# Moving a norm and its squares to a tile's boundary in a two-layer decoder kernel

## Chip, cores and metric

One Trainium2 chip, all 8 cores. The time is in device microseconds of the slowest core. A run gives one time; the kernel before has three of them.

## What is computed

Two layers of a hybrid decoder, for prompt rows and for sample rows. Cut to what matters here:

```python
def _layer(x, c, pos, attend, conv_prev, p):
    mod = jnp.dot(jax.nn.silu(c), p['w_ada']) + p['b_ada']
    sh_a, sc_a, g_a, sh_f, sc_f, g_f = [m[:, None, :] for m in jnp.split(mod, 6, axis=-1)]
    h = _rmsnorm(x, p['g_attn']) * (1 + sc_a) + sh_a
    q, k, v, zu, zv = jnp.split(h @ p['w_in'], IN_SPLITS, axis=-1)
    ...
    a_out = attend(q, k, v, p['sinks'])
    u = jax.nn.gelu(zu)
    vg = _layernorm(jax.nn.gelu(zv).reshape(b, t, GMLP_GROUPS, GMLP_GW), p['ln_g'], p['ln_b'])
    s_out = _spatial_gate(u, vg, p['w_s'], p['b_s'])
    x = x + g_a * (jnp.concatenate([a_out, s_out], axis=-1) @ p['w_out'])
    h = _rmsnorm(x, p['g_ffn']) * (1 + sc_f) + sh_f
    ...
```

The change concerns the first `_rmsnorm` of a layer: the sum of squares over the 1024 features of each row of x, and what follows from it.

## The kernel before

Each core holds its rows of x in SBUF (XT, features on partitions) as 20 columns of 128 rows in the first layer and 19 in the second. A column is a block; two blocks make a tile (ten tiles per layer). A layer is an attention part, which goes block by block, and a feed-forward part in three passes. The first column of a layer has only keys and values.

The order of the work is written out by hand. `flow` (L179 on) makes one list of steps, and each of the five engines walks through it and issues what is its own of a step. So a step's place in the list sets its place in the queue of every engine that it touches. The steps that matter, for a first block F and a last block L of a tile T:

- `sq` (ScalarE L891, `squares_x`): one instruction, XT squared into hA, the bf16 input buffer of the tile's parity. It first waits for the tile's x (a DMA by SP, asked for two tiles ahead) and until TensorE has projected the tile two before it, which had the same buffer.
- `nrm`: on TensorE (`norm_x`) eight products of the squares with a matrix of ones, into a bank of the ring; on ScalarE (`rstd_of`, L878 and L879) Ln and Exp, which give the reciprocal root.
- `xr` and `h`: VectorE L1075 scales x, ScalarE L906 modulates it into hA, in four parts.
- `qkv`, `ss`, `qn`, `rope`, `tqk`: the projection of the block two ahead, ScalarE's L982, L988, L992 and L993, VectorE's L1159 and L1164, POOL's L1342 to L1350, and the transposes of the block one ahead (copied out by L999).
- `zv`, `u`: the gMLP's projections of the next tile, with gelu on ScalarE (L952, L959); `lnst`, `lnr`, `xh` their norm, the last one on VectorE L1137 and POOL L1364 and L1366.
- `sc`, `mask`, `pv`, `on`: scores in two halves (L750), exponential (ScalarE L973), mask (VectorE L1143), values (L767), division (VectorE L1155). The second half's scores reuse the bank and wait for the first half's exponential.
- `to`, `z`, `mix`: transposes of the attention's output (L790), the spatial gate's products (L798, L800), ScalarE's copy into mixT (L1008), and VectorE's gate into mixT (L1177).
- `wo`, `xadd`: w_out's products for the tile before, in four pieces 0 to 3, and VectorE's addition into XT (L1189). Pieces 0 and 1 are done in F (0 behind the first scores, 1 behind the second), 2 and 3 in L. Piece 0 waits for `mix` and the gate of the block just ended.
- `ada`, `lada`: products for the modulation vectors (L610 with scT), and POOL's loads of the weight for the product two further on (L1278), each issued once the product that had its buffer is done. The first layer has two in most blocks, the second one.

The helper `group` issues all runs of accumulating products, so they carry the line L610.

The steps `nrm`, `zv`, `u`, `tqk`, `wo`, `bias` and `fn` share a ring of two PSUM banks (ps_ring). The bank follows from the step's place among them, and `ring_free` (L618 on) makes TensorE wait for the reader of the step two places before:

```python
ring = [s for s in steps if s[0] in ("nrm", "zv", "u", "tqk", "wo", "bias") or s[0] == "fn" and s[1].p == 0]
...
return PS[6 + ring_at[kind, number(X), arg] % 2]
```

That reader is ScalarE's Ln for `nrm`, its copy or gelu for `tqk`, `zv` and `u`, and VectorE's addition for `wo`.

In a steady F, TensorE's order before is: scores 0, wo 0, scores 1, wo 1, qkv, ada, tqk, pv, nrm of the tile two ahead, zv twice, u twice, to, z. In L: scores 0, wo 2, scores 1, qkv, ada, tqk, pv, wo 3, to, z. Then the next tile's F. On ScalarE, `sq` stands in F behind the exponential of scores 1 and ahead of L982. The first tile has no w_out piece; the second one's F has none either, and its L has all four pieces, for the tile before.

Of the kernel before, what the change touches and what calls it, by code (L numbers as in the profile page):

```python
# [159 lines left out]
def flow(plans, passes):  # L160
# [5 lines left out]
    def gelus(T):  # L166
        return [("zv", B, 0) for B in T.full] + [("u", T, p) for p in range(2)]
# [7 lines left out]
    def act(A, v):  # L175
        out, f = [], v // 2
        if v % 2:
            if f + NWG < NF:
                out += [("lup", A, f + NWG)]  # L179
            elif not A.last:  # L180
                out += [("lup", passes[A.l][A.p + 1], f + NWG - NF)]
            elif A.l == 0:
                out += [("lwin", 1, (f - NF + NWG + 1) % NWG)]
        out += [("act", A, v)]
        if v % 2 and f in (3, 5, 7):
            out += [("ldn", A, (f - 3) // 2)]
        return out
# [10 lines left out]
    def attention(l):  # L198
        tiles, blks = plans[l]
        front, out = passes[l][0], []  # L200
        first_ups = list(front.order)

        def up():
            return [("up", front, first_ups[0])]

        def taps():
            v = first_ups.pop(0)
            return [("cw", front, v)] + (act(front, front.order[front.at[v] - 1]) if front.at[v] else [])

        pairs_left = list(range(NPRE, NLATE) if l == 0 else range(NLATE, 48))  # L210

        def tile(i):
            return tiles[i] if 0 <= i < len(tiles) else None

        def ada(n, B):
            out = []
            for j in pairs_left[:n]:
                out += [("ada", j, B), ("lada", j, 0)]
                if j % 4 == 3:
                    mods.append(j // 4)  # L220
            del pairs_left[:n]
            return out

        unmixed, mods = None, []
        for i, B in enumerate(blks):
            T, attn = B.T, not B.kv_only
            first, last = B is T.blks[0], B is T.blks[-1]
            before, after, after2 = tile(T.idx - 1), tile(T.idx + 1), tile(T.idx + 2)
            proj = blks[i + 2] if i + 2 < len(blks) else None
            pairs = [] if before is None or (before.idx == 0 and first) else ([0, 1, 2, 3] if before.idx == 0 else [0, 1, 2, 3] if len(T.blks) == 1 else [2 * B.b, 2 * B.b + 1])  # L230
            h1, h2 = pairs[:len(pairs) // 2], pairs[len(pairs) // 2:]
            tail = len(blks) - 1 - i
            xs = [[(k, after2, j) for k in ("xr", "h")] if after2 else [] for j in range(4)]
            if tail == 2:
                out += [("kv", l, 0)]
            long = first and not last
            if first and T.idx > 0:
                out += [("xh", X, 0) for X in T.full[1:]]
            out += [("sc", B, 0)] if attn else []
            out += [("mix", unmixed, 0)] if unmixed else []  # L240
            unmixed = None
            if tail == 1:
                out += [("fn", front, 0), ("fr", front, 0)]
            if tail == 0 and l == 1:
                out += up()
            out += [("wo", before, p) for p in h1]
            if tail == 0 and l == 0:
                out += up()
            if tail == 0:
                out += [("fn", front, 1)] + taps()  # L250
            if last and after:
                out += [("lnr", after, 0)]
            out += [("mask", B, 0), ("sc", B, 1)] if attn else []
            out += [("mod", n, B) for n in mods]
            del mods[:]
            if i == 1:
                out += [("bias", l, 0), ("bias", l, 1)] + held
            out += [("xadd", before, p) for p in h1]
            if tail == 1:
                out += [("fs", front, (0, 0)), ("fs", front, (0, 1))]  # L260
            if tail == 0:
                out += [("fr", front, 1)] + up()
            if last and after:
                out += [("xh", after.full[0], 0)]
            if last:
                out += xs[2]
            if first and after2 and (l, i) != (1, 0):
                out += [("sq", after2, 0)]
            if i == 0:
                out += [("wst", l, 0)]  # L270
            if long:
                out += [("wo", before, p) for p in h2]
            out += [("qkv", proj, 0)] if proj else []
            if tail == 2:
                loads = [("lup", front, f) for f in range(NWG)]
            if l == 0 or i > 1:
                out += ([("lwo", l, 0)] if i == 1 else []) + ada(0 if (l, i) == (0, 2) else 2 if l == 0 and i < 13 else 1, B)
            out += [("tqk", blks[i + 1], 0)] if i + 1 < len(blks) else []
            out += [("mask", B, 1), ("pv", B, 0)] if attn else []
            if tail == 0:  # L280
                out += [("fs", front, (1, 0)), ("fs", front, (1, 1))] + taps() + up() + [("ot", B, 0)]
            if long:
                out += [("xadd", before, p) for p in h2]
            if first and after2:
                out += [("nrm", after2, 0)]
            if last:
                out += xs[3]
            if tail == 0:
                out += []
            out += [("ss", proj, 0)] if proj else []  # L290
            out += [("on", B, 0)] if attn else []
            if tail == 0:
                out += [("fs", front, (1, 2)), ("fs", front, (1, 3)), ("close", front, 0)]
            if tail == 1:
                out += [("fs", front, (0, 2)), ("fs", front, (0, 3))]
            if tail == 0:
                out += taps() + up()
            if not long:
                out += [("wo", before, p) for p in h2]
            out += [("qn", proj, 0), ("rope", proj, 0)] if proj else []  # L300
            if tail == 2:
                out += loads
            if i == 0:
                held = xs[0] + xs[1]
            elif first and after:
                g, st = gelus(after), [("lnst", X, 0) for X in after.full]
                out += g[0:1] + xs[0] + g[1:2] + st[0:1] + xs[1] + g[2:] + st[1:]
            if tail == 2:
                out += [("fq", front, 0)]
            out += [("to", B, 0), ("z", B, 0)] if attn else []  # L310
            if long and attn:
                unmixed = B
            elif attn:
                out += [("mix", B, 0)]
            if not long:
                out += [("xadd", before, p) for p in h2]
            if tail == 1:
                out += [("edge", front, 0), ("fq", front, 1)]
            if tail == 0:
                out += taps()  # L320
        assert not pairs_left and not mods
        for p in range(4):
            if p % 2 == 0:
                out += up()
            out += [("wo", tiles[-1], p), ("xadd", tiles[-1], p)]
            if p % 2 == 0:
                out += taps()
        return out
# [27 lines left out]
    def opening_second():  # L356
# [3 lines left out]
        return out + [("lnst", tiles[1].full[0], 0)] + z[1:2] + [("lnst", tiles[1].full[1], 0)]  # L360

    steps += opening_first() + attention(0) + ffn(0) + opening_second() + attention(1) + ffn(1)
    return steps

# [1245 lines left out]
```

## Time and profile before

| | us |
|---|---|
| runs: 1693.14, 1693.78, 1689.83; median | 1693.14 |
| the profiled execution: its time | 1688.9 |
| its span on the slowest core (core 7) | 1687.4 |
| spans of the eight cores | 1677.0 to 1687.4 |
| TensorE busy (93% of the span) | 1561.7 |
| VectorE busy (66%) | 1114.7 |
| ScalarE busy (58%) | 982.6 |
| POOL busy (44%) | 736.0 |
| attention of layer 0, about | 62 to 370 |
| attention of layer 1, about | 915 to 1165 |

PE is TensorE's products, PEld its weight loads, DVE VectorE, ACT ScalarE. In a row of the timeline the first number is the start in us from the span's start, the second the duration, xN the number of instructions merged, and the bracket the idle time just before, with who ended it. Products are pipelined, so neighbouring rows of PE overlap by some tenths.

### The profile page before, as it was taken

The page shows a single profiled execution, that of the slowest core. Times are in us where ns is not written, and L with a number is a line of the kernel's source. Part 1 is how long each engine was busy: PE and PEld are TensorE (multiplying, and loading weights), DVE is VectorE, ACT ScalarE, POOL GpSimd, SP SyncE. Part 2 cuts the span into 40 slices and gives each one's busy share as a digit, 9 for nine tenths or more (in the row PEclk, how much of TensorE's full clock was granted, in tenths as well). Part 3 has the DMA queues.
Part 4 walks back from the last instruction along what each step waited for, and adds up shares of the span by engine and source line. Part 5 has one row for each costly group of instructions (what it writes and reads, how often), then busy time and mean ns, then how long its engine had stood idle before and what let it go on. Part 6 is the DMA issues. An engine that isn't in the chain of part 4 may idle for free.

```text
span 1687.4 us, 32992 instructions; the slowest of 8 cores (1677.0 to 1687.4 us)
## 1 busy us (share of the span) xinstructions
PE 1561.7 (93%) x11572; PEld 991.3 (59%) x11572; DVE 1114.7 (66%) x2227; ACT 982.6 (58%) x1780; POOL 736.0 (44%) x1012
## 2 busy tenths in 40 slices
PE   1679999889999999999998899987899999999998
PEld 1346666656555555555565567665566666666665
DVE  0256666679963997479834566675897389748972
ACT  2566777555652666267743677846566266627750
POOL 3266575644430444035513757664444044404530
PEclk9879999999999999999998799998999999999999
DMA  9985652247853675448683222105496388638826
GB/s 176 192 149 101 126 103 51 33 72 132 139 106 52 107 132 95 80 71 144 114 157 69 46 39 39 27 9 93 85 167 111 69 167 145 105 69 172 139 62 138
DMA packets 59808, 172.26 MB, mean 102 GB/s; under 512 B 13040, under 2 KB 22768, under 8 KB 59136
## 3 DMA queue, kind: packets, MB, share of 16 engines
q0 software_dynamic: 44768, 146.00, 51.8%
q1 hardware_dynamic: 14880, 24.14, 5.3%
q8 instruction: 98, 1.61, 0.4%
q14 instruction: 62, 0.51, 0.1%
HBM read 301.47 MB, written 11.49 MB: 185 GB/s over the span
## 4 chain that ended last, share of the span: by engine, by line
PE 79%; DVE 7%; DMA 5%; issue 3%; ACT 3%; POOL 2%; another core or an unknown queue 0%; DVEq 0%; ACTq 0%; POOLq 0%
PE ps_ring L610 25%; PE ps_pv L865 20%; PE ps_qkv L610 18%; PE ps_scores L610 13%; DMA sb_OV<-w_in 3%; DMA sb_OV<-w_ada 2%; DVE sb_OV L1250 1%; DVE sb_OV L1252 1%; PE ps_pv L767 1%; PE ps_scores L750 1%; DVE sb_OV L1219 1%; ACT sb_OV L973 1%; POOL sb_OV L1364 1%; PE ps_pv L610 1%; DVE sb_XT L1189 0%
## 5 line engine op out<-in xcount | busy, mean ns | idle before, releaser
L610 PE MATMUL ps_ring<-sb_OV 128*128 128x256 bf16 (+6 forms) x3560 | 510.0, 298 | 18.3 <-DVE sb_OV L1177 7.8
L610 PEld LDWEIGHTS ps_ring<-sb_OV 128*128 128x128 bf16 x3560 | 330.0, 99 | 176.2 <-issue 39.3
L610 PE MATMUL ps_qkv<-sb_OV 128*128 128x370 bf16 (+4 forms) x2080 | 371.5, 333 | 12.4 <-DMA sb_OV<-w_in 6.4
L1408 POOL TENSOR_TENSOR sb_OV<-sb_OV 128x390 bf16<-128x390 f32 (+1 forms) x196 | 193.6, 988 | 270.5 <-ACT sb_OV L1054 152.2
L865 PE MATMUL ps_pv<-sb_OV 128*128 128x390 bf16 (+3 forms) x1920 | 311.1, 321 | 0.0
L610 PEld LDWEIGHTS ps_qkv<-sb_OV 128*128 128x128 bf16 x2080 | 205.2, 100 | 160.9 <-issue 35.0
L865 PEld LDWEIGHTS ps_pv<-sb_OV 128*128 128x128 bf16 x1920 | 187.6, 98 | 116.2
L610 PE MATMUL ps_scores<-sb_OV 128*128 128x370 bf16 (+2 forms) x1408 | 242.9, 326 | 5.1 <-DVE sb_OV L1252 5.1
L610 PEld LDWEIGHTS ps_scores<-sb_OV 128*128 128x128 bf16 x1408 | 137.5, 98 | 95.4 <-issue 7.0
L1261 DVE SCALAR_TENSOR_TENSOR sb_XT<-ps_pv,sb_MOD,sb_XT 128x390 f32<-128x390 f32 (+1 forms) x80 | 48.9, 611 | 185.1 <-PE ps_pv L865 185.1
L1049 ACT ACTIVATE sb_OV<-ps_qkv,sb_small 128x368 f32<-128x368 f32 (+2 forms) x184 | 121.5, 665 | 84.4 <-PE ps_qkv L610 82.9
L1049 ACT ACTIVATE sb_OV<-ps_ring,sb_small 128x368 f32<-128x368 f32 (+2 forms) x168 | 111.9, 666 | 76.0 <-PE ps_ring L610 76.0
L1049 ACT ACTIVATE sb_OV<-ps_scores,sb_small 128x368 f32<-128x368 f32 (+2 forms) x176 | 116.7, 665 | 67.3 <-PE ps_scores L610 67.3
L1054 ACT ACTIVATE sb_OV<-sb_OV 128x368 f32<-128x368 f32 (+2 forms) x264 | 134.0, 510 | 4.4 <-DVE sb_OV L1252 4.4
L1250 DVE SCALAR_TENSOR_TENSOR sb_OV<-ps_qkv,sb_small,sb_OV 128x368 f32<-128x368 f32 (+2 forms) x184 | 112.1, 609 | 24.8 <-ACT sb_OV L1049 21.7
L1364 POOL TENSOR_SCALAR sb_OV<-sb_OV 128x128 f32<-128x128 f32 x148 | 89.6, 613 | 79.5 <-DVE sb_OV L1137 79.4
L1252 DVE SCALAR_TENSOR_TENSOR sb_OV<-ps_qkv,sb_small,sb_OV 128x368 f32<-128x368 f32 (+2 forms) x184 | 112.6, 612 | 6.5
L906 ACT ACTIVATE sb_OV<-sb_OV,sb_MOD 128x256 bf16<-128x256 f32 (+1 forms) x152 | 80.5, 587 | 60.2 <-DVE sb_OV L1075 36.4
L1250 DVE SCALAR_TENSOR_TENSOR sb_OV<-ps_scores,sb_small,sb_OV 128x368 f32<-128x368 f32 (+2 forms) x176 | 107.2, 609 | 8.9 <-ACT sb_OV L1049 5.9
L1252 DVE SCALAR_TENSOR_TENSOR sb_OV<-ps_scores,sb_small,sb_OV 128x368 f32<-128x368 f32 (+2 forms) x176 | 107.7, 612 | 6.2
L1250 DVE SCALAR_TENSOR_TENSOR sb_OV<-ps_ring,sb_small,sb_OV 128x368 f32<-128x368 f32 (+2 forms) x168 | 102.4, 610 | 11.8 <-ACT sb_OV L1049 8.6
L1342 POOL TENSOR_TENSOR sb_OV<-sb_OV 128x640 f32<-128x640 f32 (+1 forms) x39 | 63.3, 1623 | 103.4 <-DVE sb_OV L1164 103.4
(141 smaller groups left out, 1817.9 us busy)
## 6 DMA issues: line engine op xcount, KB each, us to landing
sb_OV<-w_ffn_in POOLq DMA_DIRECT2D x132, 512.0 KB, 6.9
sb_OV<-w_ffn_out POOLq DMA_DIRECT2D x48, 704.0 KB, 7.8
sb_OV<-w_ada POOLq DMA_DIRECT2D x48, 512.0 KB, 9.6
sb_XT<-xT SPq DMA_DIRECT2D x7, 1024.0 KB, 8.6
yT<-sb_XT SPq DMA_DIRECT2D x2, 2944.0 KB, 18.4
sb_OV<-w_in POOLq DMA_DIRECT2D x8, 512.0 KB, 7.0
sb_OV<-w_out POOLq DMA_DIRECT2D x2, 2048.0 KB, 19.4
sb_XT<-xT POOLq DMA_DIRECT2D x3, 1024.0 KB, 33.6
```

Of the source, the lines that this page charges most:

```text
L610: ins = e.matmul(out, a, b, start=i == 0, stop=i == len(pairs) - 1)
L750: ins = e.matmul(S[:, kv, :], keys[r, 4, :], q[r, 0:4, :], start=True, stop=True)
L865: ins = e.matmul(PS[4 + u % 2][:, 0:B.AW], WD[n % NWD][:, f, :], act_row(A, f, B), start=f == 0, stop=f == NF - 1)
L906: ins = e.activation(hA[T.par][:, k, 0:T.pw], tmp[j % 2][:, c, 0:T.pw], AF.Identity, bias=MOD[T.l][:, k, 0:1], scale=MOD[T.l][:, 8 + k, 0:1])
L1049: e.activation(conv[half][t % NCV][:, 0:B.OW], ps[:, 2:B.N], AF.Identity, bias=conv_bT[:, l, j:j + 1], scale=conv_wT[:, l, 2, j:j + 1]).th ...
L1054: e.activation(cg, cg, AF.Silu)._wait_ge(*DVE_CONV.at((A.n, v, 0, 0))).then_inc(*ACT_SILU.up((A.n, v)))
L1250: e.scalar_tensor_tensor(dst, ps[:, 1:B.N - 1], conv_wT[:, l, 1, j:j + 1], dst, ALU.mult, ALU.add)._wait_ge(*ACT_CONV.at((A.n, v, half))). ...
L1252: e.scalar_tensor_tensor(dst, ps[:, 0:B.N - 2], conv_wT[:, l, 0, j:j + 1], dst, ALU.mult, ALU.add)._wait_ge(*DVE_CONV.at((A.n, v, half, 1) ...
L1261: e.scalar_tensor_tensor(xs, yb[:, 0:B.W], MOD[l][:, 40 + m, 0:1], xs, ALU.mult, ALU.add)._wait_ge(*PE_DOWN.at((A.n, u))).then_inc(*DVE_FX ...
L1342: e.tensor_tensor(qkn[:, c0:640], qkn[:, c0:640], gqk[:, c0:640], ALU.mult)._wait_ge(*DVE_QN.at(B.n)).then_inc(*POOL_ROPE.up((B.n, "g")))
L1364: ins = e.tensor_scalar(zg, zg, lnr[:, B.b, j:j + 1], lnb[:, B.b, j:j + 1], ALU.mult, ALU.add)
L1408: e.tensor_tensor(act_row(A, f, B), as_row(conv[0][i][:, 0:B.OW], f, B), as_row(conv[1][i][:, 0:B.OW], f, B), ALU.mult).then_inc(*POOL_ACT ...
```

## The change

`sq` of tile T+3 is issued at the end of tile T's last block, ahead of `mix`; before it was issued in the first block of tile T+1, behind the second scores. `nrm` of tile T+2 is issued in the first block of tile T between the first scores and `wo` 0; before it stood behind `pv` and `xadd` 1. Tiles 0 to 2 of each layer keep their places.

```diff
             out += [("sc", B, 0)] if attn else []
+            if first and after2 and i > 0:
+                out += [("nrm", after2, 0)]
             out += [("mix", unmixed, 0)] if unmixed else []
...
-            if first and after2 and (l, i) != (1, 0):
+            if i == 0 and l == 0:
                 out += [("sq", after2, 0)]
...
-            if first and after2:
+            if i == 0:
                 out += [("nrm", after2, 0)]
...
             out += [("to", B, 0), ("z", B, 0)] if attn else []
+            if last and tile(T.idx + 3):
+                out += [("sq", tile(T.idx + 3), 0)]
             if long and attn:
                 unmixed = B
```

The order on TensorE at a boundary is then: z (of L), scores 0, nrm, wo 0, scores 1, wo 1. On ScalarE: L992 and L993, L891, L1008, L973, L878 and L879, L973.

## Rows read from the trace of the kernel before

**Rows 1.** The page, its first line.

```profile
span 1687.4 us, 32992 instructions; the slowest of 8 cores (1677.0 to 1687.4 us)
```

**Rows 2.** Windows: us, busy (x instructions) by engine, PEclk, DMA share, GB/s.

```profile
1000.00:1100.00 100.00, 96.15 (x922) 67.72 (x920) 66.77 (x176) 77.21 (x136) 64.55 (x84) 1.00 0.19 33
```

**Rows 3.** Waits of PE, 940 to 1130 us: total, times, longest.

```profile
PE ps_ring L610 <- DVE sb_OV L1177: 3.9, 6, 0.7
```

**Rows 4.** Timeline of PE, 1017 to 1030 us: start, us, what, idle and releaser.

```profile
1019.01 1.91 PE L610 MATMUL ps_ring<-sb_OV 128*128 128x256 bf16 x16 [0.66 <-DVE sb_OV L1177]
...
1026.70 1.03 PE L610 MATMUL ps_ring<-sb_OV,sb_ones 128*128 128x256 bf16 x8
...
1027.57 2.75 PE L610 MATMUL ps_ring<-sb_OV 128*128 128x512 bf16 x12
```

**Rows 5.** Timeline of PE, first layer: its waits for w_ada.

```profile
168.27 0.55 PE L610 MATMUL ps_pv<-sb_scT,sb_OV 128*128 128x17 bf16 x16 [1.09 <-DMA sb_OV<-w_ada]
...
197.69 0.55 PE L610 MATMUL ps_pv<-sb_scT,sb_OV 128*128 128x17 bf16 x16 [1.28 <-DMA sb_OV<-w_ada]
...
226.09 0.55 PE L610 MATMUL ps_pv<-sb_scT,sb_OV 128*128 128x17 bf16 x16 [0.49 <-DMA sb_OV<-w_ada]
```

**Rows 6.** The page, DMA issues: size, median us to landing.

```profile
sb_XT<-xT SPq DMA_DIRECT2D x7, 1024.0 KB, 8.6
```

**Rows 7.** Timeline of ACT, the same tile boundary.

```profile
1016.71 0.21 ACT L993 ACTIVATE sb_OV<-sb_OV 128x10 f32<-128x10 f32 x1
...
1017.30 0.60 ACT L1008 ACTIVATE sb_OV<-ps_pv 128x512 bf16<-128x512 bf16 x1 [0.37 <-PE ps_pv L790]
...
1018.39 1.02 ACT L973 ACTIVATE sb_OV<-ps_scores 128x1024 bf16<-128x1024 f32 x1 [0.50 <-PE ps_scores L750]
...
1021.28 1.02 ACT L973 ACTIVATE sb_OV<-ps_scores 128x1024 bf16<-128x1024 f32 x1 [1.87 <-PE ps_scores L750]
...
1022.20 1.90 ACT L891 ACTIVATE sb_OV<-sb_XT 128x2048 bf16<-128x2048 f32 x1
```

**Rows 8.** The chain of waits, end of the second attention: start, us, what.

```profile
1142.32 2.67 ACT sb_OV L919
...
1145.04 4.87 PE ps_ring L610 x24
```

**Rows 9.** Timeline of DVE, the same tile boundary.

```profile
1018.07 0.69 DVE L1177 TENSOR_TENSOR sb_OV<-ps_pv,sb_OV 128x512 bf16<-128x512 f32 x1 [0.28 <-PE ps_pv L800]
...
1018.67 0.87 DVE L1189 SCALAR_TENSOR_TENSOR sb_XT<-ps_ring,sb_MOD,sb_XT 128x256 f32<-128x256 f32 x2
```

**Rows 10.** The chain of waits, first layer, one loop.

```profile
153.52 3.07 POOL sb_OV L1364 x4
...
157.89 0.61 POOL sb_OV L1278
...
158.50 9.52 DMA sb_OV<-w_ada
...
169.79 7.83 PE ps_ring L610 x56
```

**Rows 11.** Timeline of PE, first boundaries of both layers.

```profile
104.37 0.61 PE L750 MATMUL ps_scores<-sb_OV 64*128 64x512 bf16 x2 [1.31 <-ACT sb_OV L973]
...
130.93 3.18 PE L610 MATMUL ps_ring<-sb_OV 128*128 128x256 bf16 x16 [0.81 <-DVE sb_XT L1189]
...
934.74 0.61 PE L750 MATMUL ps_scores<-sb_OV 64*128 64x512 bf16 x2 [1.31 <-ACT sb_OV L973]
...
962.91 3.57 PE L610 MATMUL ps_ring<-sb_OV 128*128 128x256 bf16 x16 [0.59 <-DVE sb_XT L1189]
```

**Rows 12.** Timeline of ACT, first boundary of the first layer.

```profile
101.48 0.60 ACT L1008 ACTIVATE sb_OV<-ps_pv 128x512 bf16<-128x512 bf16 x1 [0.82 <-PE ps_pv L790]
...
103.10 1.02 ACT L973 ACTIVATE sb_OV<-ps_scores 128x1024 bf16<-128x1024 f32 x1 [1.02 <-PE ps_scores L750]
```

**Rows 13.** Timeline of PE, start of the second attention, a norm.

```profile
917.29 1.86 PE L610 MATMUL ps_ring<-sb_OV,sb_ones 128*128 128x256 bf16 x8 [3.59 <-ACT sb_OV L952]
```

## The prediction

> **What bounds the kernel now.** I read the page first: span 1687.4 us, in an execution that took 1688.9 us [rows 1]. Then the windows. In a stretch of the second layer's attention TensorE is busy 96.15 of 100 us, ScalarE 77.21 and VectorE 66.77 [rows 2]. So there is no second engine to relieve; what can be won is TensorE's idle time, about 1 us per tile. Then its waits in that stretch: the largest entry is 3.9 us in 6 waits of at most 0.7 us, each released by L1177, VectorE's gate of the block just ended [rows 3]. The reader is to see that a tile's boundary is where the change works, and how small the hole is. The timeline shows one: w_out's first product starts at 1019.01 after 0.66 us idle, so the scores before it ended at 1018.35; the norm's eight products stand much later, from 1026.70 until the next group at 1027.57, so 0.87 us of TensorE [rows 4]. Last I looked in the first layer for holes of another kind: three waits for w_ada at TensorE, 1.09, 1.28 and 0.49 us [rows 5].
>
> **What the change moves.** Nothing is computed more or less. For tiles 3 to 9 of each layer, 14 tiles, two things move. Squares (one ScalarE instruction, 1.90 us) go from behind the second exponential of a tile's first block to the end of the block before, ahead of the copy to mixT. The norm (eight products on TensorE, Ln and Exp on ScalarE) goes from behind the values' products to the place between the first scores and w_out's first product. Neither issues a DMA or any POOL or SP instruction, and no program order changes on POOL, SP or VectorE. The x tiles that the squares read are asked for two tiles ahead and land in 8.6 us [rows 6]; a move by part of one block costs nothing there. Square follows an exponential today with no table load between [rows 7], so I count none.
>
> **A steady boundary** (tiles 3 to 7, five per layer, ten). Worked out on the clock of one boundary [rows 4, 7, 9].
> - ScalarE ends the pair of L992 and L993 at 1016.92 and idles 0.37 us before the copy, then 0.50 us before the exponential [rows 7]. The squares fill this: 1016.92 to 1018.82. The copy ends at 1019.42, the exponential at about 1020.4 instead of 1019.41, late by 1.90 - 0.87 = 1.03 us. Who waits for that: the second scores. They stand behind w_out's pair of 1.9 us, which hides it.
> - TensorE, free at 1018.35, now waits for the squares. A wait that sits on the product itself passed 0.05 us after ScalarE's end (1142.32 + 2.67, then 1145.04) [rows 8]. The norm runs 1018.87 to 1019.74. Queued behind it is w_out, the bound engine's next work.
> - w_out itself waits for three things: the copy (1019.42), the gate (1018.07 + 0.69 = 1018.76), and, new, the ring bank. The ring alternates over two banks in program order; the norm takes the first slot, so w_out's first product inherits the bank whose reader is the residual addition of the product before it. VectorE ends that at 1018.67 + 0.87 = 1019.54 [rows 9]. Before, only the second product waited for it, much later. Today 0.25 us lie between the gate's end (1018.76) and w_out [rows 4, 9], the price of a wait that stands as an instruction by itself: 1019.79. The second product now waits for the norm's Ln, which follows the exponential on ScalarE and has w_out's first product as cover.
> - So w_out starts at 1019.79 instead of 1019.01, 0.78 late, and 0.87 is gone from where the norm stood: a gain of 0.09 us. The stall is not filled, it moves to stand before the norm, with ScalarE's squares as releaser. Ten times: **-0.9 us**. Bounds: -0.14 each if the wait instruction costs nothing (the norm's end, 1019.74, decides), +0.31 each if the squares are seen after 0.25 us and w_out's waits add 0.25 behind the norm (1018.82 + 0.25 + 0.87 + 0.25 = 1020.19): -1.4 to +3.1.
>
> **The w_ada stretch** (first layer, three tiles). A tile's last block issues two loads on POOL, at 157.89 and the next at 158.50, and the second lands 9.52 us later, when TensorE has been waiting in the next tile's first block. The issue is itself the end of a chain from the previous such product: TensorE's run of 56 products (7.83 us, which is norm 8, values 16, u 32), gelu, exponential, mask, residual, L1364 on POOL (153.52 in the loop before) [rows 10]. The norm is 0.87 of that run. Moved ahead of w_ada's products, it leaves this loop and stands in the part in which TensorE waits for the DMA. Hence the wait shrinks by up to 0.87: 0.87 + 0.87 + 0.49 = **-2.2 us**. Bounds: 0 if ScalarE or VectorE rather than TensorE carries the loop there, -2.9 if the whole of the three waits goes.
>
> **The first boundaries of a layer** (tile 1, tile 2). At tile 1 there is no w_out; TensorE idles 1.31 us before the second scores, in both layers, for the exponential [rows 11]. In the first layer ScalarE idles 0.82 + 1.02 = 1.84 us there [rows 12], so the squares delay it by 0.06; the norm fits in the hole, but these rows run at the lower clock, where a norm takes 1.86 us [rows 13], so the scores come 0.4 late against 0.87 saved: -0.4. In the second layer I take the steady delay of ScalarE, 1.03, against 0.87: +0.1. At tile 2 the hole is 0.81 and 0.59 us, released by a residual addition [rows 11]; now the norm inherits that wait: about +0.1 each. Sum **-0.1 us**. Bounds: -0.87 each if the hole swallows the norm, +0.9 each if a norm at the lower clock costs 1.86 where it cost 0.87 to 1.03: -3.5 to +3.6.
> On those slow rows: a norm at the lower of TensorE's two levels costs 1.86 us against 1.03 at the higher [rows 4, 13]. The Trainium skill (TensorE: Matmul & The Clock Gate, section "What's actually happening") says that a cold start is an amount of time and not a number of matmuls; by that the norm only takes the place of other slow products and tile 2 costs +0.1, as I take, where the row taken alone would give +0.9 at each.
>
> **Sum**: -0.9 - 2.2 - 0.1 = -3.2 us. The profiled 1688.9 would be 1685.7; it lies 4.2 us under the median of the runs, 1693.14, and I carry the difference over: 1689.9 us. A change of 0.3% is 5.1 us, about what a measurement of this kernel can tell from none.
>
> **The rivals.**
> - *The stall is really filled.* If w_out finds its bank and mixT ready when the norm ends and the norm starts as soon as the scores end, each steady boundary gains its 0.66 us: -6.6 - 2.2 - 0.1 = -8.9, 1684.2 us. For it: gate and copy are done before the norm would end. Against: squares of 1.90 us in 0.87 us of idle time, and the residual addition at 1019.54. Chance 0.18.
> - *The w_ada wait stays* (another step of the loop carries it): -1.0, 1692.1 us. For it: four instructions of L1364, 3.07 us, stand in the chain and may stretch [rows 10]. Against: the 56 products are in the chain. Chance 0.17.
> - *ScalarE's delay reaches TensorE* (the slower side). Price 1.03 us at each of the 12 boundaries with a w_out, +12.4 - 3.2 = +9.2, 1702.3 us. It decides once the exponential ends after w_out's pair does, about 1021.7: 1.3 us later than I work out. For it: copy, exponential, Ln and Exp now all stand behind the squares. Against: the 1.9 us of w_out. Chance 0.08. The Trainium skill (TensorE: Matmul & The Clock Gate, section "Architectural detail") calls ScalarE's queue strictly first in, first out; that is why nothing can pass the squares, and the delay is there, whatever hides it.
> - *The change doesn't do what it says*: the order of steps is plain in the diff, and no w_out is earlier. I give this nothing of its own.
> - The forecast: 0.57.
>
> **Numbers.** 1689.9 is the likeliest case. Its bounds added up reach from -7.8 (1685.3) to +6.7 (1699.8), which takes every unknown at the same end at once; half of the upper part is enough. The range 1684.5 to 1696.5 holds that, the w_ada rival and part of the first; outside stay the slower case (0.08) and about half of the filled stall. Faster by over 5.1 us: 0.18 plus a tenth of the forecast, 0.24. Slower: 0.08. Within: 0.68.
>
> **What the changed profile would show.** The wait of L610 on L1177 at a tile's start gone; in its place a wait of the norm's products on ScalarE L891 of 0.4 to 0.7 us, and perhaps a short one of w_out on VectorE L1189. ScalarE with no gap between L993, L891, L1008 and L973. The three w_ada waits at about 0.2, 0.4 and 0. The distance of two tiles in the second layer shorter by about 0.1 us. I am wrong if that distance shrinks by 0.5 or more, if it grows, if TensorE waits for L973 before the second scores of a first block, or if the w_ada waits keep their size.

## The result and the profile after

The changed kernel takes 1684.78 us (median of 6 runs) against 1694.3 us for the kernel before (median of 6). In some executions, whatever the kernel, the cores of one half of the chip or of both show a lower granted clock throughout and the time is several per cent longer, as in one of these six (1927.27 us; the median of the other five is 1684.27); such executions, and such cores of a profile, are left out of every ratio, mean span and mean over cores below. The ratio is 0.9952, with a 95% interval of 0.9939 to 0.9965: 8.1 us less, by more than the 0.3% that the measurement tells from no change. The profiled execution took 1685.28 us, 0.5 us from the median; that of before, 1688.9 us, lay well under its own. The two profiles alone would say 3.6 us. Part of that is their starts: TensorE's first scores come at 86.1 us in the profile after and at 84.5 in the two of before (means of the eight cores; the second is that of the repetition below), ahead of every step that the change moves. The size therefore comes from the ratio, and the profiles tell only where it lies.

The page of the changed kernel, its span, then busy time, share of the span and instructions of each engine:

```profile
span 1683.7 us, 32992 instructions; the slowest of 8 cores (1674.8 to 1683.7 us)
...
PE 1562.8 (93%) x11572; PEld 991.9 (59%) x11572; DVE 1114.1 (66%) x2227; ACT 981.4 (58%) x1780; POOL 733.5 (44%) x1012
```

The work is the same, and no engine's total has moved by more than 3 us: the page doesn't show where the time went, and the boundaries have to be read one by one.

**A steady boundary.** Timeline of TensorE on core 7, as in [rows 4] (columns: start, duration, engine, line, what, idle time before and its releaser). Every line number behind the edit is 4 higher than before: L614 was L610, L895 the squares' L891, L977 the exponential's L973, L1181 and L1193 the gate and the residual addition (L1177, L1189).

```profile
1014.22 0.39 PE L754 MATMUL ps_scores<-sb_OV 64*128 64x512 bf16 x2
1015.06 1.05 PE L614 MATMUL ps_ring<-sb_OV,sb_ones 128*128 128x256 bf16 x8 [0.45 <-ACT sb_OV L895]
1015.95 1.91 PE L614 MATMUL ps_ring<-sb_OV 128*128 128x256 bf16 x16
1017.79 0.39 PE L754 MATMUL ps_scores<-sb_OV 64*128 64x512 bf16 x2
```

The same boundary on ScalarE:

```profile
1012.97 0.21 ACT L997 ACTIVATE sb_OV<-sb_OV 128x10 f32<-128x10 f32 x1
1013.09 1.91 ACT L895 ACTIVATE sb_OV<-sb_XT 128x2048 bf16<-128x2048 f32 x1
1014.91 0.58 ACT L1012 ACTIVATE sb_OV<-ps_pv 128x512 bf16<-128x512 bf16 x1
1015.39 1.01 ACT L977 ACTIVATE sb_OV<-ps_scores 128x1024 bf16<-128x1024 f32 x1
...
1018.22 1.02 ACT L977 ACTIVATE sb_OV<-ps_scores 128x1024 bf16<-128x1024 f32 x1 [1.09 <-PE ps_scores L754]
```

and on VectorE:

```profile
1014.32 0.69 DVE L1181 TENSOR_TENSOR sb_OV<-ps_pv,sb_OV 128x512 bf16<-128x512 f32 x1 [0.28 <-PE ps_pv L804]
1014.93 0.87 DVE L1193 SCALAR_TENSOR_TENSOR sb_XT<-ps_ring,sb_MOD,sb_XT 128x256 f32<-128x256 f32 x2
```

The scores end at 1014.61. The norm begins 0.45 us later, released by the squares. w_out begins 1.34 us behind the scores where it began 0.66 behind them [rows 4]: right behind the norm, without idle time, and also 0.15 us behind the residual addition, which ends at 1015.80. The two end together. ScalarE has no gap from L997 to the first exponential, where it had two, of 0.37 and 0.50 us [rows 7]. The second scores don't wait for it: the exponential ends at 1016.40, w_out's pair at 1017.86.

TensorE's waits in 940 to 1130 us (columns: who waited for whom, us in total, times, longest):

```profile
PE ps_ring L614 <- ACT sb_OV L895: 1.7, 4, 0.5
PE ps_ring L614 <- DVE sb_XT L1193: 1.6, 2, 0.8
PE ps_ring L614 <- DVE sb_OV L1181: 0.7, 1, 0.7
```

Six waits on the gate, 3.9 us [rows 3], have become one of 0.7 on the gate, four on the squares and two on the residual addition, 4.0 us together. One of the two on the residual addition is that of tile 2, which was there before too (0.59 us [rows 11]), so like for like it is 4.5 us before and 4.0 after. At a steady boundary the idle time went from 0.66 us ahead of w_out to 0.45 ahead of the norm. Put another way: w_out comes 0.68 us later, and 0.87 us is gone from where the norm stood.

**The first two boundaries of the second layer**, timeline of TensorE on core 7, before (the pause ahead of the boundary, then the products for q, k and v behind the second scores of [rows 11], and those of the block after it):

```profile
931.96 0.38 PE L790 MATMUL ps_pv<-sb_idb,sb_OV 128*128 128x128 bf16 x4 [1.60 <-DVE sb_OV L1155]
...
935.29 5.24 PE L610 MATMUL ps_qkv<-sb_OV 128*128 128x512 bf16 x16
...
953.07 4.42 PE L610 MATMUL ps_qkv<-sb_OV 128*128 128x512 bf16 x16
```

and after:

```profile
933.19 1.89 PE L614 MATMUL ps_ring<-sb_OV,sb_ones 128*128 128x256 bf16 x8 [0.45 <-ACT sb_OV L895]
935.01 0.61 PE L754 MATMUL ps_scores<-sb_OV 64*128 64x512 bf16 x2
935.55 4.68 PE L614 MATMUL ps_qkv<-sb_OV 128*128 128x512 bf16 x16
...
951.91 2.76 PE L614 MATMUL ps_qkv<-sb_OV 128*128 128x512 bf16 x16
...
959.90 1.86 PE L614 MATMUL ps_ring<-sb_OV,sb_ones 128*128 128x256 bf16 x8 [0.81 <-DVE sb_XT L1193]
961.55 2.79 PE L614 MATMUL ps_ring<-sb_OV 128*128 128x256 bf16 x16
```

The hole of 1.31 us before the second scores is filled but for 0.45 us, and the norm sticks out of it: the second scores begin 2.27 us behind the end of the first. Then, in the next block, 16 equal products take 2.76 us where they took 4.42: 1.66 us that no wait shows. The windows of both (columns: stretch, its length, TensorE's busy time and instructions, granted clock, DMA share, GB/s), before:

```profile
952.00:954.00 2.00, 1.26 (x7) 1.00 0.00 0
954.00:956.00 2.00, 2.00 (x7) 0.50 0.01 4
956.00:958.00 2.00, 2.00 (x29) 0.65 0.00 0
```

and after:

```profile
952.00:954.00 2.00, 2.00 (x12) 1.00 0.00 0
954.00:956.00 2.00, 2.00 (x57) 1.00 0.02 4
956.00:958.00 2.00, 1.14 (x29) 1.00 0.00 0
```

0.50 is the lower of the two levels, 1.2 GHz, and 1.00 is 2.4 GHz. The stretch at the lower one is gone from here.

**By tile, over all cores.** The time of a kernel is that of its slowest core, and which one that is changes from run to run. So I took the starts of every tile's scores on all eight cores of one profile and averaged (us; "before" is the mean of two profiles, that of the kernel before and its repetition, below):

| tile | layer 0 before | after | layer 1 before | after |
|---|---|---|---|---|
| 1 | 27.48 | 26.64 | 28.26 | 26.39 |
| 2 | 29.05 | 29.15 | 29.11 | 28.13 |
| 3 | 27.81 | 27.56 | 26.92 | 26.71 |
| 4 | 28.11 | 27.93 | 26.90 | 26.70 |
| 5 | 27.65 | 27.45 | 26.93 | 26.70 |
| 6 | 27.76 | 27.62 | 26.97 | 26.74 |
| 7 | 31.97 | 31.80 | 29.02 | 29.36 |

Tiles 1 and 2 give 3.6 us, four fifths of it in layer 1. Of the ten steady tiles, nine give about 0.2 each; tile 7 of layer 1 loses 0.3. The rows add up to -5.1 us; where the rest of the 8.1 lies, they don't show. From 930 to 975 us, the time at the lower clock (twice the missing share of the granted clock, added over stretches of 2 us, mean of the cores) fell from 13.2 and 13.9 us in the two profiles of before to 8.3 us: with half of a slow stretch lost, 2.6 us, which accounts for most of the 2.85 us of tiles 1 and 2 of that layer.

### The profile page after: what moved, and what is told of

The parts are those of the page before. It is cut to its first block, busy times and chain, and to the rows that moved or that the text cites. A ratio compares the mean times of both kernels' runs of the same rounds, so it can differ in the third digit from the quotient of the medians.

```text
span 1683.7 us, 32992 instructions; the slowest of 8 cores (1674.8 to 1683.7 us)
## 1 busy us (share of the span) xinstructions
PE 1562.8 (93%) x11572; PEld 991.9 (59%) x11572; DVE 1114.1 (66%) x2227; ACT 981.4 (58%) x1780; POOL 733.5 (44%) x1012
## 4 chain that ended last, share of the span: by engine, by line
PE 79%; DVE 5%; DMA 5%; ACT 5%; issue 3%; POOL 2%; another core or an unknown queue 0%; DVEq 0%; ACTq 0%; POOLq 0%
PE ps_ring L614 25%; PE ps_pv L869 20%; PE ps_qkv L614 19%; PE ps_scores L614 13%; DMA sb_OV<-w_in 3%; DMA sb_OV<-w_ada 2%; ACT sb_OV L895 1%; DVE sb_OV L1223 1%; ACT sb_OV L910 1%; PE ps_scores L754 1%; DVE sb_XT L1193 1%; PE ps_pv L614 1%; PE ps_pv L771 1%; ACT sb_OV L977 1%; ACT sb_OV L923 0%
## 5 line engine op out<-in xcount | busy, mean ns | idle before, releaser
L614 PE MATMUL ps_ring<-sb_OV 128*128 128x256 bf16 (+6 forms) x3560 | 510.9, 298 | 11.5 <-DMA sb_OV<-w_in 3.4
L614 PEld LDWEIGHTS ps_ring<-sb_OV 128*128 128x128 bf16 x3560 | 330.1, 99 | 166.5 <-issue 27.3
L614 PE MATMUL ps_qkv<-sb_OV 128*128 128x370 bf16 (+4 forms) x2080 | 368.8, 332 | 8.4 <-DVE sb_OV L1240 4.0
L614 PEld LDWEIGHTS ps_qkv<-sb_OV 128*128 128x128 bf16 x2080 | 204.5, 99 | 155.2 <-issue 28.3
L614 PE MATMUL ps_scores<-sb_OV 128*128 128x370 bf16 (+2 forms) x1408 | 243.0, 326 | 5.1 <-DVE sb_OV L1256 5.1
L614 PEld LDWEIGHTS ps_scores<-sb_OV 128*128 128x128 bf16 x1408 | 137.5, 98 | 95.6 <-issue 6.8
L1254 DVE SCALAR_TENSOR_TENSOR sb_OV<-ps_ring,sb_small,sb_OV 128x368 f32<-128x368 f32 (+2 forms) x168 | 102.5, 610 | 11.5 <-ACT sb_OV L1053 8.3
L1256 DVE SCALAR_TENSOR_TENSOR sb_OV<-ps_ring,sb_small,sb_OV 128x368 f32<-128x368 f32 (+2 forms) x168 | 102.9, 612 | 5.9
```

The costliest lines, as they stand in the source:

```text
L614: ins = e.matmul(out, a, b, start=i == 0, stop=i == len(pairs) - 1)
L1254: e.scalar_tensor_tensor(dst, ps[:, 1:B.N - 1], conv_wT[:, l, 1, j:j + 1], dst, ALU.mult, ALU.add)._wait_ge(*ACT_CONV.at((A.n, v, half))). ...
L1256: e.scalar_tensor_tensor(dst, ps[:, 0:B.N - 2], conv_wT[:, l, 0, j:j + 1], dst, ALU.mult, ALU.add)._wait_ge(*DVE_CONV.at((A.n, v, half, 1) ...
```

## The experiments

Each kernel was timed beside the kernel before on its chip. Besides the ratio I give the mean span of all eight cores over a kernel's runs: it leaves out the draw of the slowest core. Three batches ran on different chips, with the kernel before at a median of 1688.1 us (first four), 1689.6 (next four) and 1691.0 (last two); its mean core at 1682.3, 1683.2 and 1684.8.

**The kernel before once more** (no edit), for the noise.

> The kernel before, run as if it were a change. Ratio 1.000 within 0.15%. Its second profile gives eight more cores of before: if the time of a layer's first tiles differs between cores by 1.5 to 2 us with the same instructions (as in the profile of before: 26.9 or 28.6 us for tile 1 of the second layer), the granted clock there falls by chance and means over cores have to be compared. If the lucky and unlucky cores are the same ones as before, it is something fixed.

Ratio 0.9996 (0.9987 to 1.0004), mean core -0.3 us. Tile 1 of layer 1 takes 26.9 us on one core and 28.6 to 28.8 on seven; in the first profile of before it took 26.8 to 27.1 on three cores. One of the three is the same core, the other two have changed sides. The same instructions: the difference isn't fixed to cores, and a single core's row of it says little.

**The squares alone moved, the norm left** (on the kernel before):

```
             out += [("to", B, 0), ("z", B, 0)] if attn else []
+            if last and tile(T.idx + 3) and (T.idx + 1 > 0):
+                out += [("sq", tile(T.idx + 3), 0)]
...
-            if first and after2 and (l, i) != (1, 0):
+            if first and after2 and (l, i) != (1, 0) and not (T.idx > 0):
                 out += [("sq", after2, 0)]
```

> Only the squares are moved to the end of the block before; the norm stays where it was. Both theories: nothing gained on TensorE's path, since no product moves; ScalarE's first exponential is late by 1 us behind w_out's pair. Steady tile of the second layer 26.9 us, no change, ratio 1.000 +- 0.002. If ScalarE's delay mattered, slower. If it is faster by 2 us or more, part of the gain is ScalarE's and not the norm's place.

Ratio 1.0043 (1.0031 to 1.0055): slower by 7.3 us, mean core +6.5. I had expected nothing. TensorE at a steady boundary, core 2:

```profile
1021.79 0.39 PE L754 MATMUL ps_scores<-sb_OV 64*128 64x512 bf16 x2
1023.41 0.81 PE L614 MATMUL ps_ring<-sb_OV 128*128 128x256 bf16 x6 [1.24 <-ACT sb_OV L1012]
```

and ScalarE there:

```profile
1020.66 1.91 ACT L895 ACTIVATE sb_OV<-sb_XT 128x2048 bf16<-128x2048 f32 x1
1022.48 0.58 ACT L1012 ACTIVATE sb_OV<-ps_pv 128x512 bf16<-128x512 bf16 x1
```

The squares push the copy to mixT (L1012) back; w_out waits for it 1.24 us instead of 0.66 and begins 0.35 us behind its end, and the steady tile grows from 26.92 to 27.47 us. So the squares' new place has a price of 0.55 us a boundary (twelve boundaries have a w_out: 6.6 us), and it is the norm standing in that hole that covers it. ScalarE's delay does reach TensorE, but through the copy, not through the exponential as my slower rival had it.

**The change at tiles 1 and 2 alone, and at tiles 3 to 7 alone** (each condition of the change with a bound on the tile):

```
+            if first and after2 and (T.idx in (1, 2)):     # the other: T.idx > 2
+                out += [("nrm", after2, 0)]
```

> The change at the boundaries of tiles 1 and 2 of each layer alone (4 of 14). Theory A (these holes hold the gain, the norm keeps TensorE at work where its clock falls): 5 to 6 us of the 8 stay, ratio about 0.997. Theory B (steady boundaries and w_ada hold it): at most 1 us, ratio 0.9995.

> The change at the boundaries of tiles 3 to 7 alone (10 of 14). Theory A: 10 times 0.2 us and some of w_ada, 2 to 3 us, ratio about 0.9985. Theory B: 6 to 8 us, ratio 0.9955. Steady tile of the second layer 26.70 us as in the changed kernel by both.

Tiles 1 and 2: 0.9974 (0.9964 to 0.9984), -4.4 us, mean core -5.1. Tiles 3 to 7: 0.9983 (0.9974 to 0.9991), -2.9 us, mean core -2.4. Together -7.3 of the 8.1, each with an interval of about 1.5 us either way. In the second the steady tile of layer 1 is 26.71 us, as in the full change, and tile 1 stays at 27.7.

**Work without use in the hole, the norm not moved** (on the kernel before; 16 products of 128 columns where the change puts the norm, at tiles 1 and 2):

```
             out += [("sc", B, 0)] if attn else []
+            if first and T.idx in (1, 2):
+                out += [("fill", B, 0)]
...
+                elif kind == "fill":
+                    e.wait_ge(*DVE_GATE.at(X.n - 1))
+                    for _ in range(16):
+                        e.matmul(PS[5][:, 0:128], ones[:], ones[:], start=True, stop=True)
```

> The kernel before, with 16 products of 128 columns (constants with constants, into a bank that nobody reads; they add work and leave out nothing) at the place where the change puts the norm, for tiles 1 and 2 of each layer. The norm stays at its old place. Clock theory (the norm gains there because it keeps TensorE at work, so that it runs less long at the lower clock): time at the lower clock between 930 and 975 us, mean over the cores, falls from 13.2 and 13.9 us to about 8, tile 1 of the second layer from 28.0 and 28.5 us to about 27; ratio 0.998. Rival (the gain is the norm's 0.87 us gone from the old place): the products cost up to 0.9 us at each of 4 places, ratio 1.001, and the time at the lower clock stays.

Ratio 0.9975 (0.9962 to 0.9988), mean core -4.5 us: all that the change wins at these tiles, with work only added. Its first boundary of layer 1 on core 3:

```profile
927.40 1.87 PE L678 MATMUL ps_pv<-sb_ones 128*128 128x128 bf16 x16
929.21 0.61 PE L756 MATMUL ps_scores<-sb_OV 64*128 64x512 bf16 x2
929.75 3.24 PE L612 MATMUL ps_qkv<-sb_OV 128*128 128x512 bf16 x16
...
945.62 2.76 PE L612 MATMUL ps_qkv<-sb_OV 128*128 128x512 bf16 x16
```

The useless products are followed by useful ones of 3.24 and 2.76 us where 5.24 and 4.42 stood. Time at the lower clock in 930 to 975 us is 5.9 us a core against 13.2 and 13.9, less than the 8 that I had expected. This settles it: what is won there is TensorE's clock.

**More such fillers, on the changed kernel** (16 products at three more idle places of each layer: in the last block of tile 1, and of tiles 0 and 8).

> The changed kernel with the same 16 products at three more places of each layer where TensorE idles 1.1 to 2.2 us (end of tile 0, second scores of tile 1's last block, end of tile 8). Clock theory: less time at the lower clock around 935 to 960 and 1115 to 1130, each such stretch avoided gives back half of itself; ratio to before 0.992 to 0.994. Rival: no effect or the cost of the products, 0.995 to 0.996.

Ratio 0.9946 (0.9930 to 0.9963), mean core -7.3 us. Against the changed kernel's 0.9952 the times don't tell it apart, and I had expected 0.992 to 0.994. No row of its profile is used here.

**The squares in two halves** (on the changed kernel; the norm's first four products wait for the first half only):

```
-                e.activation(hA[T.par][:, :, 0:T.W], ..., AF.Square).then_inc(*ACT_SQ.up(T.n))
+                for c in range(2):
+                    e.activation(hA[T.par][:, 4 * c:4 * c + 4, 0:T.W], ..., AF.Square).then_inc(*ACT_SQ.up((T.n, c)))
```

> The changed kernel with the squares as two instructions of four feature groups each, and the norm's first four products waiting for the first only. Theory of the ring (w_out's first product can't start before the residual addition L1193 is done): the norm starts when the scores end, the wait of 0.45 us on the squares goes, and a wait of w_out on L1193 of 0.3 to 0.4 us takes its place; steady tile of the second layer 26.6 to 26.7 us, ratio to before 0.995. Rival (the ring doesn't hold it): 26.3 us, ratio 0.992.

Ratio 0.9956 (0.9941 to 0.9971), the steady tile 26.70 us as in the changed kernel. TensorE and VectorE at a steady boundary:

```profile
1012.46 0.39 PE L758 MATMUL ps_scores<-sb_OV 64*128 64x512 bf16 x2
1012.78 1.23 PE L658 MATMUL ps_ring<-sb_OV,sb_ones 128*128 128x256 bf16 x8
1014.18 1.91 PE L614 MATMUL ps_ring<-sb_OV 128*128 128x256 bf16 x16 [0.18 <-DVE sb_XT L1198]
```

```profile
1013.17 0.87 DVE L1198 SCALAR_TENSOR_TENSOR sb_XT<-ps_ring,sb_MOD,sb_XT 128x256 f32<-128x256 f32 x2
```

TensorE's weight loads waited there for the second half of the squares (who waited for whom, us in total, times, longest, 970 to 1110 us):

```profile
PE ps_ring L614 <- DVE sb_XT L1198: 1.5, 5, 0.8
PEld ps_ring L658 <- ACT sb_OV L900: 1.4, 5, 0.3
```

The norm now begins right behind the scores, 0.45 us sooner, but its last four products still wait for ScalarE, and it ends 1.16 us behind the scores. w_out stays where it was, 1.33 us behind them (1012.85 to 1014.18), 0.14 us behind the residual addition, which ends at 1014.04. Nothing is gained. The ring bank fits as the holder, as the forecast had it, but so does the copy to mixT, which stands behind both halves of the squares on ScalarE:

```profile
1013.25 0.58 ACT L1017 ACTIVATE sb_OV<-ps_pv 128x512 bf16<-128x512 bf16 x1
```

It ends at 1013.83, 0.35 us ahead of w_out, the same distance as with the squares alone, where only the copy was late.

**Halves, and the residual addition ahead of the gate** (on the kernel just above, in the last block of each tile; `tail` counts the blocks of the layer still to come, so the last three of a layer are left as they are):

```
+            if last and tail > 2:
+                out += [("xadd", before, p) for p in h2]
             out += [("to", B, 0), ("z", B, 0)] if attn else []
...
-            if not long:
+            if not long and not (last and tail > 2):
                 out += [("xadd", before, p) for p in h2]
```

> As the halves, and VectorE adds w_out's last piece before it gates instead of behind it. Theory of the ring: w_out's wait is now the gate's, 0.2 to 0.3 us; steady tile about 26.5 us. If the gate becomes later than the copy and the norm together, it gives the gain back: 26.7 us.

1679.89 us, ratio 0.9936 (0.9919 to 0.9953), with the last run below (0.9937) the fastest; against the halves alone on the same chip -3.7 us, mean core -2.9. The steady tile doesn't move (26.70 us on cores 4 to 7 of its profile), where I had expected 26.5. TensorE and ScalarE on core 5:

```profile
1001.07 0.39 PE L760 MATMUL ps_scores<-sb_OV 64*128 64x512 bf16 x2
1001.39 1.23 PE L660 MATMUL ps_ring<-sb_OV,sb_ones 128*128 128x256 bf16 x8
1002.80 1.91 PE L616 MATMUL ps_ring<-sb_OV 128*128 128x256 bf16 x16 [0.17 <-issue]
```

```profile
1001.87 0.58 ACT L1019 ACTIVATE sb_OV<-ps_pv 128x512 bf16<-128x512 bf16 x1
```

The bank was free since 1001.69 here, and w_out still comes 1.34 us behind the scores. It isn't the norm that holds it either, as TensorE idles for 0.17 us behind the norm. What fits is the copy again: it ends at 1002.45, 0.35 us ahead of w_out. So bank and copy held w_out to within 0.02 us of each other, and lifting the one alone moves nothing. That the copy is the other holder is read from these three distances of 0.35 us; no run moved the copy, and none took the squares from in front of it. The gain is elsewhere: tile 2 of layer 1 takes 26.55 us on those cores, where the halves alone have 28.77.

**The same order of VectorE on the changed kernel, without halves, and the same with fillers:**

> The changed kernel with VectorE's last residual addition ahead of the gate, without the squares in halves. My theory: in a steady tile w_out waits for the slower of two chains, the squares (scores end, wait 0.45 us, norm 0.88 us) and VectorE's (gate, then residual addition, done 0.15 us before w_out begins), so lifting the second alone gives nothing: layer 1's steady tiles stay at 26.70 us. What the version with both edits gained over the changed kernel lay in tile 2 of layer 1 (28.1 to 26.55 us), and where it came from is not known; if it is this order of VectorE, it shows here too (tile 2 at about 26.6, ratio to the kernel before about 0.994); if it needs the halves, tile 2 stays at 28 and the ratio is 0.995, as of the changed kernel. Rival: both holders are equal partners and the steady tile falls by a further 0.1 to 0.2 us.

> As the run before it, with 16 products of 128 columns without use at three more idle places of each layer (the last block of tile 1 ahead of its second scores; the last blocks of tiles 0 and 8 ahead of the transposed products). My theory: these keep TensorE's granted clock up in the first two boundaries of a layer, the same time that the order of VectorE won, so the gains overlap in part: ratio 0.9925 to 0.994, time at the lower clock between 930 and 975 us at 3 to 6 us a core. Rival: the two are independent and add, 0.9925 or less. Rival on the other side: the products stand in front of work that no longer has a hole there, and the ratio is above 0.995.

Without halves: 1682.03 us, ratio 0.9946 (0.9934 to 0.9957), mean core -9.3 (with halves: -9.4). The ratio lies between the two that I had named (0.994 and 0.995) and doesn't tell them apart; the tile does. Tile 2 of layer 1 is 26.70 us, steady tiles 26.70. So the order of VectorE does it and the halves aren't needed; the rival, that steady tiles fall too, is out. TensorE at tile 2, core 0:

```profile
955.49 1.05 PE L616 MATMUL ps_ring<-sb_OV,sb_ones 128*128 128x256 bf16 x8 [0.45 <-ACT sb_OV L897]
956.37 1.91 PE L616 MATMUL ps_ring<-sb_OV 128*128 128x256 bf16 x16
```

Against 959.90 and 961.55 of the changed kernel, above, the norm waits 0.45 us for the squares and not 0.81 for the ring bank, and both groups take 1.05 and 1.91 us, the times of the higher level, for 1.86 and 2.79. The hole shrinks by 0.36 us; the rest of the 1.4 us of this tile goes with the clock (time at the lower level in 930 to 975 us: 5.2 us a core for 8.3). w_out follows the norm without idle time here, 1.33 us behind the scores as in the changed kernel, though the bank is free long before: with the squares in one piece the norm itself holds it.

With fillers: ratio 0.9937 (0.9923 to 0.9951), mean core -9.4, so nothing on top that these runs can show. Core 5 of it:

```profile
932.74 1.05 PE L620 MATMUL ps_ring<-sb_OV,sb_ones 128*128 128x256 bf16 x8 [0.45 <-ACT sb_OV L908]
...
934.67 2.76 PE L620 MATMUL ps_qkv<-sb_OV 128*128 128x512 bf16 x16
...
956.74 1.89 PE L620 MATMUL ps_ring<-sb_OV,sb_ones 128*128 128x256 bf16 x8 [0.45 <-ACT sb_OV L908]
```

The whole of tile 1's boundary now takes the times of 2.4 GHz (tile 1 takes 24.1 us, not 26.2), and the slow stretch comes at tile 2 instead (28.2, not 26.7). Time at the lower clock in 930 to 975 us falls only from 5.2 to 3.6 us, 0.8 us won, and tiles 1 and 2 of the first layer, with their fillers, take 2.2 us more than without.

## Why the prediction was right and wrong

The time, 1684.8 us, lies at the very edge of the range (1684.5; without the run of 1927.27 us the median is 1684.3, just outside), and the likeliest case missed: I gave a gain of over 0.3% a chance of 0.24 and "within" 0.68. Of the three terms, one held, one was too large and one was far too small.

- **A steady boundary, -0.09 us forecast, -0.21 measured.** The mechanism held link by link: the wait on the gate gone, the norm 0.45 us behind the scores on the squares, the ring bank ready no sooner than w_out begins, the second scores covered by w_out's pair. The size was off since w_out came 0.68 us later and not 0.78. I had taken 0.25 us from the residual addition's end to w_out; it was 0.15. With that the norm's own end decides, which was the low bound (-0.14), and the run with the bank freed early bore it out: w_out didn't move. The norm began 0.45 us behind the scores and not 0.52, since ScalarE began the squares 0.1 us before the end of the instruction ahead (L997 ends at 1013.18, L895 begins at 1013.09). The ten tiles of the table sum to -1.5 us, the kernel with tiles 3 to 7 alone measured -2.9 (-4.4 to -1.5); the forecast had -0.9.
- **The stall really filled** (rival, -8.9 us in all): it has the right sum by the wrong road. The stall is filled by a third only, 0.66 us to 0.45.
- **The w_ada stretch, -2.2 us forecast: missed.** The same core's waits after the change:

```profile
158.24 0.55 PE L614 MATMUL ps_pv<-sb_scT,sb_OV 128*128 128x17 bf16 x16 [0.26 <-DMA sb_OV<-w_ada]
...
200.44 0.55 PE L614 MATMUL ps_pv<-sb_scT,sb_OV 128*128 128x17 bf16 x16 [1.83 <-DMA sb_OV<-w_ada]
```

  2.09 us in place of 2.86, where I had 0.6. And in the profile of before only cores 2 and 7 have tiles 3 to 5 of this layer long by such waits; the other six have none to lose. I took a term for the kernel from the one core that is profiled because it was the slowest. Over all cores tiles 3 to 5 fell by no more than steady tiles do.
- **The first boundaries of a layer, -0.1 us forecast, -3.6 by the tile means, -4.4 (-6.1 to -2.7) by the kernel with the change there alone: this is the step that failed.** I counted holes and norms, and asked only what a norm costs at the lower clock. The Trainium skill (TensorE: Matmul & The Clock Gate, section "What's actually happening") says that a cold start is an amount of time and not a number of matmuls. The trace agrees: the norm of 1.89 us puts the products for q, k and v of layer 1's tile 1 off by 0.95 us, and 0.56 of that comes back as they take 4.68 us for 5.24. The other half was missing from my sum: that work in the hole changes when the clock is lowered, as the fillers showed. The Trainium skill (TensorE: Matmul & The Clock Gate, section "A second HAM failure mode: psum-queue depth-cycling") tells of a kernel in which frequent short pauses between groups of products made the clock swing between its two levels. The trace agrees: on core 7, no pause of TensorE from 928 to 954 us of before is over 1.6 us, and the granted clock falls to 0.50 twice, between 932 and 934 and at 954. I had both slow rows [rows 11, 13] and took them as given.
- **ScalarE's delay reaches TensorE** (the slower side): it didn't in the changed kernel, but the squares moved alone cost 7.3 us by the copy. The rival named the exponential, with 1.3 us to spare; the copy had no such room, and only the norm's place hides it.
- **The carry-over to the median** failed. The profiled 1688.9 less 3.2 gave 1685.7, and the changed kernel's profile took 1685.28; but that one lay 0.5 us above its median, while I carried over the 4.2 us by which the profile of before lay below its own. That 1685.7 is so near is luck: two of its three terms missed. One execution of each kernel can't carry a difference of this size.

Tile 7 of layer 1 grew by 0.3 us (29.36 against 29.02; 29.05 with the change at tiles 1 and 2 alone, 29.28 at 3 to 7 alone), and no run was made for it. The two profiles say this much, on core 7: w_out comes 0.68 us later there as elsewhere, but the norm moved is that of the last tile, of one block, 0.6 us. And in the tile's last block TensorE waits for VectorE, for the mask 1.02 us where it waited 0.53, and for the division 1.9 us in both. So time saved on TensorE in between isn't kept. Whether w_out's delay is what makes VectorE late is open.

## What to carry to other kernels

Moving ready work of the bound engine into its hole can pay twice: the place that it leaves, and the clock that it keeps up; so read the granted clock around every hole of a change before pricing it by waits, and try a filler without use there, which tells the two apart in one run. Ask of each hole what stands next in line: here the norm, the copy behind the squares and the residual addition let w_out go within about 0.1 us of each other, and lifting one or two gave nothing. With eight cores, take a term only if it stands on most of them, and compare means over the cores of several runs: the kernel before and its repetition agree in that mean to 0.3 us on one chip, where single runs of it differ by over 5.

## What the hardware showed unexpectedly

- The stretch at the lower clock isn't fixed in the program: equal instructions took 26.8 to 27.1 or 28.6 to 28.9 us for tile 1 of layer 1, one core in eight or three in eight the shorter, in two runs of one kernel.
- Sixteen products without use, 1.87 us at the lower level and 1.05 at the higher, gave back more than they took: -4.5 us on the mean core for four such groups in the program. Further ones, on the changed kernels, gave nothing more that shows, and moved the slow stretch to the next boundary.
- w_out's first product stands behind three waits, each an instruction by itself: for the copy, for the gate, for the ring bank. It began 0.35 us behind the copy's end where the copy came last (squares alone), 0.25 behind the gate's where the gate did (before), and 0.15 behind the residual addition's in the changed kernel and the halves, where that was among the last: about 0.1 us more for each wait that still stood behind.
- ScalarE's record of an instruction begins up to 0.1 us before the one ahead ends, so a chain of its durations adds up too long: L997, L895, L1012 and L977 sum to 3.71 us and span 3.43.
